# Mixing, sample attention, combination and projections of a gated decoder layer in one block, with the gate products placed between their steps

**Profiler page.** The page is one execution under the profiler, slowest core; times in us unless marked ns, Lnnn a source line. Parts: engine busy times, 40 slices in busy tenths (PEclk is TensorE's granted clock), DMA queues, the critical chain, the costliest instruction groups (busy, mean ns, idle before and its releaser), DMA issues. The chain is left out here.

```text
span 1743.4 us, 26471 instructions
## 1 busy us (share of the span) xinstructions
PE 1499.2 (86%) x8953; PEld 1326.3 (76%) x8954; DVE 943.1 (54%) x1030; ACT 784.1 (45%) x1005; POOL 377.9 (22%) x399
## 2 busy tenths in 40 slices
PE   5899999999846369999699449999999999999950
PEld 5898998999845269999588238888888888888830
DVE  4325216313453532131433658888886576679827
ACT  4228218218411131121311317878786566577813
POOL 0450270170330000000000343323232222222210
PEclk9999999999968779999899669999999999999975
DMA  6211321311235352111575229999997797699829
GB/s 196 68 59 46 95 68 38 116 48 63 85 102 152 50 182 67 61 43 49 161 259 183 64 77 332 365 370 380 384 384 274 291 339 251 259 366 373 316 104 352
DMA packets 175250, 325.71 MB, mean 187 GB/s; under 512 B 18015, under 2 KB 75233, under 8 KB 174665
## 3 DMA queue, kind: packets, MB, share of 16 engines
q1 hardware_dynamic: 164152, 306.36, 50.5%
q0 software_dynamic: 11024, 18.34, 2.9%
HBM read 298.16 MB, written 47.86 MB: 198 GB/s over the span
## 5 line engine op out<-in xcount | busy, mean ns | idle before, releaser
L1998 DVE TENSOR_TENSOR expert_lo<-expert_raw,expert_hi 128x2048 fp32r<-128x2048 f32 x186 | 417.2, 2294 | 80.7 <-ACT expert_hi L1849 80.7
L1849 ACT CAST expert_hi<-expert_raw 128x2048 fp32r<-128x2048 f32 x192 | 355.1, 1909 | 33.9 <-issue 17.0
L708 PE MATMUL psum<-w_hi,h_T_hi 128*128 128x256 f32 (+1 forms) x792 | 230.2, 291 | 4.3 <-DVE w_lo L564 2.4
L2089 PE MATMUL psum<-expert_hi,block_T_hi 128*128 128x512 f32 x576 | 228.1, 396 | 2.3 <-DVE block_T_lo L2011 2.3
L2089 PE MATMUL psum<-expert_hi,block_T_lo 128*128 128x512 f32 x576 | 225.0, 391 | 0.0
L2089 PE MATMUL psum<-expert_lo,block_T_hi 128*128 128x512 f32 x576 | 224.5, 390 | 0.0
L708 PE MATMUL psum<-w_hi,h_T_lo 128*128 128x256 f32 (+1 forms) x792 | 223.4, 282 | 0.0
L708 PE MATMUL psum<-w_lo,h_T_hi 128*128 128x256 f32 (+1 forms) x792 | 223.4, 282 | 0.0
L708 PEld LDWEIGHTS psum<-w_hi,h_T_hi 128*128 128x128 f32 (+1 forms) x792 | 141.3, 178 | 11.8 <-issue 6.4
L708 PEld LDWEIGHTS psum<-w_lo,h_T_hi 128*128 128x128 f32 (+1 forms) x792 | 141.4, 179 | 2.7
L708 PEld LDWEIGHTS psum<-w_hi,h_T_lo 128*128 128x128 f32 (+1 forms) x792 | 141.2, 178 | 2.9
(11 more groups left out here) (268 smaller groups left out, 2769.5 us busy)
## 6 DMA issues: line engine op xcount, KB each, us to landing
expert_raw<-in_w_gate_dram SPq DMA_DIRECT2D x64, 1024.0 KB, 8.9
expert_raw<-in_w_up_dram SPq DMA_DIRECT2D x64, 1024.0 KB, 7.1
expert_raw<-in_w_down_dram SPq DMA_DIRECT2D x64, 1024.0 KB, 8.4
w_raw<-in_w_in_dram SPq DMA_DIRECT2D x21, 1024.0 KB, 5.5
merged_T<-merged_T SPq DMA_DIRECT2D x8, 516.0 KB, 2.6
x_in<-in_x_prompt_dram SPq DMA_DIRECT2D x8, 512.0 KB, 4.9
cached_kv<-in_cache_kv_g_dram SPq DMA_DIRECT2D x2, 2048.0 KB, 8.3
w_raw<-in_w_o_dram SPq DMA_DIRECT2D x4, 1024.0 KB, 5.6
```

What stands on the lines that cost most here:

```text
L708: m = nc.tensor.matmul(dst, st, mv, start=(k == 0 and n == 0), stop=(k == KD - 1 and n == 2))
L1849: nc.scalar.copy(weh[:, u], wraw[:, SLOT[u]]).then_inc(s_uh[m], 1)
L1998: nc.vector.tensor_tensor(wel[:, u], wraw[:, SLOT[u]], weh[:, u].bitcast(F32), ALU.subtract).then_inc(s_ul[m], 1)
L2089: m = nc.tensor.matmul(bank(m_), x_, w_, start=(u == 0 and k == 0 and i == 0), stop=(u == 1 and k == 3 and i == 2))
```

**Old kernel.**

| what | us |
|---|---|
| median of 3 runs | 1748.6 (1746.73 to 1748.71) |
| the profiled execution | 1745.17 |
| its span, from the first to the last instruction | 1743.4 |
| PE busy | 1499.2 (86%) |
| DVE busy | 943.1 (54%) |
| ACT busy | 784.1 (45%) |
| POOL busy | 377.9 (22%) |
| granted TensorE clock, mean | 0.931 |

**Task.**

```python
h = rms_norm(x, norm1_g)
u, va, q, k, vb, gate_a, gate_b = input_projection(h, w_in, ...)   # gelu(u), LayerNorm(gelu(va)), rotary q and k
s_a = u * (tril(w_spatial) @ va_chunk + b_spatial)                 # chunks of 128 positions, 8 channel groups
outs, lses = dilated attention of 3 head groups (prompt: in blocks; sample: over the caches)
o_b = combine_by_denominator(outs, lses)                           # 3 records of each token weighted into one row of 256
merged = sigmoid(gate_a) * (s_a @ w_a_proj) + sigmoid(gate_b) * (o_b @ w_b_proj)
x = x + merged @ w_o
x = x + hierarchical_moe(rms_norm(x, norm2_g), ...)
y = rms_norm(x, final_norm_g)
```

**Patch.** Blocks 2, 3 and 4 become one block.

- All 48 gate groups are computed between the steps of mix, sample attention and combination: three ahead of the transposes of `w_spatial`, one behind them, one behind each mixing tile, two or three ahead of each sample group, one between its two transposes, two ahead of each tile's transposes (three at the last), and six at the end (`LAST`). Groups 0 to 11 use banks 2 and 3, the others 5 and 7. ACT copies every logit out, and stores three thirds at a time (516 KB, 16 stores) from its own queue.
- The 48 projection groups then follow one another with no gate product between them, in all eight banks; PE waits for the product of DVE eight groups back instead of two. The logits are loaded back for every chunk (16 loads of 516 KB on SP) and the sigmoid is taken in place.
- The mixing tiles are written over u (`s_a over u`), without a split; the split into `s_a_T_hi` and `s_a_T_lo` is done once for all tiles behind the last combination (two casts of ACT, two subtractions of DVE).
- The loads of the records move from SP's queue to POOL's. The loads and splits of gate chunks 2 to 7 move from block 4 into mix and attention.
- `merged_T` stays in SBUF, in the place of `h_T_hi`: its eight stores and nine loads go. All four `w_o` chunks are loaded and split during the projections, and the w_o block has only the split of the tiles of `merged_T` left at its start.
- The raw expert buffers move to the top of SBUF; the down halves of the first expert are loaded at the start of the routing block and no longer at tiles 4 and 5 of w_o.

The core of the diff:

```diff
+        MIX_FIRST, MIX_AFTER_T = range(0, 3), 3
+        MIX_STEP = [4 + t for t in range(NT)]
+        PRE = [range(12, 14), range(17, 20), range(23, 26)]
+        BETWEEN = [14, 20, 26]
+        POST = [range(15, 17), range(21, 23), range(27, 29)] + [range(29 + 2 * i, 31 + 2 * i) for i in range(5)] + \
+               [range(39, 42)]
+        LAST = range(42, NGS)
...
+            return bank((2, 3)[s % 2] if s < 12 else (5, 7)[s % 2])[:, 0:TC]
...
+        def gates(pe, steps):
+
+            for s in steps:
+                u, n, j = GS[s]
+                c, tok, col = NC1 + u, slice(j * TC, (j + 1) * TC), slice(n * P, (n + 1) * P)
+                pe.wait_ge(s_wl, c + 1)
+                if s >= 2:
+                    pe.wait_ge(s_gl, s - 1)
...
+                m.then_inc(s_gt, 1)
...
+        def gate_logits(act, steps):
+
+            for s in steps:
+                f, j = s // NTC, s % NTC
+                act.wait_ge(s_gt, s + 1)
+                if j == 0 and f >= 2:
+                    act.wait_ge(s_glo[f % 2], 16 * (f // 2))
+                nc.scalar.copy(glo[:, f % 2, j * TC:(j + 1) * TC], gate_bank(s)).then_inc(s_gl, 1)
+                if j == NTC - 1:
+                    act.wait_ge(s_gl, s + 1)
+                    nc.scalar.dma_start(gl_d[f], glo[:, f % 2]).then_inc(s_glo[f % 2], 16)
...
+            return bank((0, 1, 2, 3, 4, 6, 5, 7)[s % 8])[:, 0:TC]
...
+            return {1: 0, 2: 1, 4: 2, 6: 3}.get(u)
...
-                def load_records(t):
-                    if t >= 2:
-                        sp.wait_ge(s_oc, t - 1)
-                    sp.dma_start(cmb[:, t % 2], att_d[:, t * P:(t + 1) * P, :].rearrange("g t c -> t g c")) \
-                        .then_inc(s_cm[t % 2], 16)
...
                 load_group(0)
-                sp.dma_start(new[:], new_d.rearrange("n b c -> b n c")).then_inc(s_new, 16)
-                load_records(0)
-                load_records(1)
+                load_gate_chunk(sp, 2)
+                load_gate_chunk(sp, 3)
+                sp.wait_ge(s_vn, TILES)
...
+                load_gate_chunk(sp, 4)
...
                 for g in range(NG):
                     if g + 1 < NG:
                         load_group(g + 1)
-                    if g:
-                        load_records(g + 1)
                     sp.wait_ge(s_us, g + 1)
...
-                for t in range(NG + 1, NT):
-                    load_records(t)
+                    load_gate_chunk(sp, 5 + g)
+                load_unit(sp, 0)
                 sp.wait_ge(s_uso, 16 * 6 * NG)
...
+                sp.wait_ge(s_oc, TILES)
+                load_logits(0, 0)
+                load_logits(0, 1)
+                sp.wait_ge(s_wl, NCH - 1)
+                load_wo(0)
+                sp.wait_ge(s_wl, NCH)
+                load_wo(1)
+                for i in range(2):
+                    sp.wait_ge(s_glo[i], 16 * (NGS // NTC // 2))
+                for u in range(NU):
+                    if u + 1 < NU:
+                        sp.wait_ge(s_abl, u + 1)
+                        load_unit(sp, u + 1)
+                        load_logits(u + 1, 0)
+                        load_logits(u + 1, 1)
+                    if u in (3, 5):
+                        load_wo(2 + (u - 3) // 2)
...
+                pool.wait_ge(s_sa, TILES)
+                for t in range(NT):
+                    load_records(t)
+                    if t == 4:
+                        pool.wait_ge(s_ss, NG)
+                        pool.dma_start(new[:], new_d.rearrange("n b c -> b n c")).then_inc(s_new, 16)
...
+                        g, nk = t, CACHED[t]
+                        if t == 0:
+                            split_hi_chunk(act, 3)
+                        gate_logits(act, PRE[t])
+                        act.wait_ge(s_snm, g + 1)
+                        nc.scalar.activation(prs[:, 0:nk], prs[:, 0:nk], ACT.Exp, bias=sst[:, g, 0:1],
+                                             accum_out=sst[:, g, 1:2]).then_inc(s_sex, 1)
+                        if t:
+                            split_hi_chunk(act, 3 + t)
+                        gate_logits(act, [BETWEEN[t]])
+                        act.wait_ge(s_spv, g + 1)
+                        if g:
+                            act.wait_ge(s_uso, 16 * 6 * g)
+                        for half in range(2):
+                            m = nc.scalar.copy(us[:, 4 * half:4 * half + 4, :].rearrange("p b c -> p (b c)"),
+                                               psum[0:H, 2 * half:2 * half + 2, :].rearrange("p b c -> p (b c)"))
+                        m.then_inc(s_us, 1)
+                    n = 6 if t == NT else NG
+                    act.wait_ge(s_cdf, t + 1)
+                    nc.scalar.activation(wgt[0:r, 0:n], nrm[0:r, 0:n], ACT.Exp).then_inc(s_cw, 1)
+                    gate_logits(act, POST[t])
+                    if t in (3, 6):
+                        split_hi_chunk(act, 5 + t // 3)
...
+                        dve.wait_ge(s_mx, t + 1)
+                        if t >= 2:
+                            dve.wait_ge(s_sa, t - 1)
+                        link(nc.vector.tensor_tensor(mixt[:, t % 2], ps4, bsb[:], ALU.add))
+                        nc.vector.tensor_tensor(sa4, mixt[:, t % 2], sa4, ALU.mult).then_inc(s_sa, 1)
...
+                    if t in (5, 8):
+                        split_lo_chunk(dve, 6 + t // 8)
                     if t < NG:
                         group_scores(t)
                         group_max(t)
+                        if t == 0:
+                            split_lo_chunk(dve, 3)
+                        group_prob(t)
+                        if t:
+                            split_lo_chunk(dve, 3 + t)
...
+                gates(pe, LAST)
+                pe.wait_ge(s_sal, 2)
+                pe.wait_ge(s_us, NG)
                 for s, (u, n, j) in enumerate(GS):
                     tok, col = slice(j * TC, (j + 1) * TC), slice(n * P, (n + 1) * P)
-                    if s >= EARLY:
-                        pe.wait_ge(s_wl, NC1 + u + 1)
-                        pe.wait_ge(s_sg, s - 1)
-                        gate_product(s, bank(s % 2)[:, 0:TC])
                     pe.wait_ge(s_abl, u + 1)
-                    if s >= 2:
-                        pe.wait_ge(s_gp, s - 1)
+                    if s == 5:
+                        pe.wait_ge(s_ol, TILES)
+                    if s == 6:
+                        pe.wait_ge(s_gl, NGS)
+                    if s >= 8:
+                        pe.wait_ge(s_gp, s - 7)
```

More of the change, by code:

```diff
@@ L828, in build @@
-        glo_at = raw_at + 2 * KD * CW * 4 - 2 * TC * 4
-        glo = nc.alloc_sbuf_tensor_at("gate_logits_out", [P, 2, TC], F32, offset=glo_at)
[L831 to L840, removed]
-                gate_product(s, gate_bank(s))
@@ new lines, in load_gate_chunk, with gate_bank @@
+        def load_gate_chunk(sp, u):
+            c = NC1 + u
+            sp.wait_ge(s_wl, c - 1)
+            sp.dma_start(raw[:, c % 2], w_in_v[:, :, CHUNKS[c][2]:CHUNKS[c][2] + CW]).then_inc(s_w[c % 2], 16)
+        def gate_bank(s):
+            return bank((2, 3)[s % 2] if s < 12 else (5, 7)[s % 2])[:, 0:TC]
[6 more added lines that the diff above has]
+                    pe.wait_ge(s_gl, s - 1)
+                for k in range(KD):
+                    for i, (w_, x_) in enumerate(((wh, hh), (wh, hl), (wl, hh))):
+                        m = nc.tensor.matmul(gate_bank(s), w_[:, c % 2, k, col], x_[:, k, tok],
+                                             start=(k == 0 and i == 0), stop=(k == KD - 1 and i == 2))
+                m.then_inc(s_gt, 1)
@@ new lines, in _, with wo_hi @@
+                copy_o(NT)
+                gate_logits(act, LAST[0:1])
+                unit_hi(act, 0)
+                act.wait_ge(s_oc, TILES)
+                for half in range(2):
+                    nc.scalar.copy(sah[:, 2 * half:2 * half + 2, :], uT[:, 2 * half:2 * half + 2, :]).then_inc(s_sah, 1)
+                    gate_logits(act, LAST[1 + half:2 + half])
+                gate_logits(act, LAST[3:])
+                def wo_hi(c):
+                    act.wait_ge(s_wo[c % 2], 16 * (c // 2 + 1))
+                    nc.scalar.copy(woh[:, c], raw[:, c % 2]).then_inc(s_woh, 1)
@@ L1214, in _ @@
             @block.tensor
             def _(pe):
+                gates(pe, MIX_FIRST)
+                pe.wait_ge(s_mc, 16 * 8)
+                for g in range(8):
+                    m = nc.tensor.transpose(bank(6 + g // 4)[:, (g % 4) * P:(g % 4 + 1) * P], wsp[:, g, :], ident[:])
+                    if g % 4 == 3:
+                        m.then_inc(s_wsT, 1)
+                gates(pe, [MIX_AFTER_T])
+                pe.wait_ge(s_wsm, 2)
+                for t in range(NT):
+                    pe.wait_ge(s_vn, t + 1)
+                    if t >= 2:
+                        pe.wait_ge(s_sa, t - 1)
+                    for g in range(8):
+                        dst = bank(t % 2)[64 * (g % 2):64 * (g % 2) + 64, (g // 2) * P:(g // 2 + 1) * P]
```

(5 more changed lines are left out.)

651 lines of the change are left out of this document (255 added, 396 removed).

**After the run.** New time over old: 0.9354, so faster.

The changed kernel takes **1632.5 us** (1631.9 to 1634.2) against 1747.7 for the one before on the same chip: a ratio of **0.9354, 95% interval 0.9342 to 0.9365**. The forecast was 1640, its range 1628 to 1664.

What follows compares the result with a forecast made beforehand. PE bounds projections and w_o, while chains it waits for bound mix and attention. With 280.7 us of dense PE work, the first `x_mixed` comes 108.3 us earlier: 1745.2 - 108.3 = 1636.9, 1640 as a median, range 1628 to 1664.

Steps and rivals of the forecast that it cites:

- What bounds it: Projections and w_o bound by PE; mix and attention by chains of other engines, with 70 us of PE idle time.
- PE's work: PE's dense work in the new block, from gates to projections: 280.7 us, ending at 737.4 instead of 834.9.
- The pairs of transposes behind the combination: Nine pairs on PE at 2 x 0.28 us, 5.0 us in all, called an upper value.
- handovers: PE's loss between groups in the block: 2.1 us, bounded by 0 and twice that.
- The eight transposes of `w_spatial`: PE's transposes for mixing, at 0.28 us each: 2.2 us.
- The boundary: From PE's last projection matmul to its first w_o matmul: 3.8 us, then 2.6 for cast and subtraction; w_o at 743.8.
- the first tile: From PE's start of w_o to the first `x_mixed`: 12.5 us, between 10.9 and 14.7.
- The covers: PE's gate or projection work hides other engines' chains beside it, in mixing, combination, sample groups and projections.
- The thinnest: Sample groups: about 17 us of query-row load and DVE scores under some 19.5 us of PE work, 2.5 us spare.
- The rival on transfers: Attention's added loads slow landings to 20 us, opening holes of 8 to 24 us: about 1652, 1648 to 1664; chance 0.20.
- Behind the block: After the first `x_mixed` nothing should change; the down halves' load is covered by 16 us against 12.4 to land.
- The step from the profiled time to the median: The profiled execution, 1745.17, lay 3.4 us below the median of 1748.6; so 1636.9 became 1640.

Runs made afterwards that it cites:

- e2: Against the changed kernel, gate groups 29 to 41 moved from ahead of combined tiles 3 to 8 to behind the combination; ratio 0.9564.
- e3: Against the changed kernel, gate groups 4 to 11 moved from behind each mixing tile to behind all eight tiles; ratio 0.9416.
- e4: Against the changed kernel, the gate group between each sample group's two transposes moved behind the sample group; ratio 0.9400.
- e10: Against the changed kernel, one gate group instead of three ahead of the scores of sample groups 1 and 2, the others behind the combination; ratio 0.9440.
- e8: Against the changed kernel, all gate groups use one bank at a time, so PE waits for ACT's copy of every group; ratio 0.9512.

**Why the prediction was right.**

- **What bounds it.** Right: PE is dense over the whole block, at 1.00. The kernels with gates taken away show the reason: e2, e3, e4 and e10 each bring a chain back, and their blocks are 38.1, 9.9, 6.4 and 13.5 us longer (each alone; they need not add). No run takes out by itself the stay of `merged_T` in SBUF, the single split of s_a or the two block boundaries that went; their share of the 109.8 us is not shown.
- **PE's work.** 280.7 us were forecast, 276.3 came (454.93 to 731.24). Four terms were mis-sized. The pairs of transposes behind the combination cost 0.24 each instead of 0.56, read from ACT's gate copies in the combination, two gate groups and one pair apart, beside two copies in `LAST`, one gate group apart:

```profile
597.43 0.45 ACT L941 COPY gate_logits_out<-psum 128x344 f32<-128x344 f32 x1 [3.33 <-PE psum L930]
...
605.21 0.45 ACT L941 COPY gate_logits_out<-psum 128x344 f32<-128x344 f32 x1 [3.34 <-PE psum L930]
...
655.63 0.45 ACT L941 COPY gate_logits_out<-psum 128x344 f32<-128x344 f32 x1 [3.33 <-PE psum L930]
...
659.40 0.45 ACT L941 COPY gate_logits_out<-psum 128x344 f32<-128x344 f32 x1 [3.32 <-PE psum L930]
```

  7.78 less 2 x 3.77 is 0.24; 3.77 / 24 is 0.157 a matmul, nearly the 0.158 that was forecast. Since 0.157 is also the distance of two matmuls inside a group, handovers cost nothing, instead of 2.1. The eight transposes of `w_spatial` take 0.79 from the first of them to the next gate matmul, instead of 2.2:

```profile
466.33 1.04 PE L1326 MATMUL psum<-ident,w_spatial_rows 128*128 128x128 f32 x8
467.12 0.40 PE L930 MATMUL psum<-h_T_hi,w_hi 128*128 128x344 f32 x1
```

  A mixing tile costs more, 5.00 less 3.77 = 1.23 instead of 0.99:

```profile
471.04 1.09 PE L1337 MATMUL psum<-w_spatial_T,va 128*64 128x128 f32 x16
...
476.04 1.09 PE L1337 MATMUL psum<-w_spatial_T,va 128*64 128x128 f32 x16
```

  So 2.9, 2.1 and 1.4 us too much stood against 1.9 too little, which makes the 4.4 but for 0.1. The errors were sizes of small terms; that the work was dense was right.
- **The boundary.** 6.4 us forecast to PE's w_o, 5.2 measured; the first tile 12.5 forecast, 13.7 measured, because the first 5.3 us of w_o run at the lower clock. That the sum, 18.9, comes out as forecast is luck: two errors of 1.2 cancel.
- **The start.** 1.8 us lie ahead of the block. The prediction had no term for it. It is not put down to the change: some of the kernels made from the changed one start the block as late as the kernel before (e4 at 457.19), though nothing ahead of it was edited.
- **The covers.** All held. The thinnest was put at 2.5 us and was 3.2 and 3.7. The records and the query rows landed faster than in the earlier trace rows (7.5 against 12.7 us, 10.7 against 12.4), under a DMA share of 0.5 to 0.6 in all stretches but one (issues of the block: KB each, median us to landing):

```profile
gate_logits<-gate_logits_out ACTq DMA_DIRECT2D x16, 516.0 KB, 2.8
...
records<-att_records POOLq DMA_DIRECT2D x8, 396.0 KB, 7.5
sample_q_rows<-sample_qkv SPq DMA_DIRECT2D x3, 1024.0 KB, 10.7
```

  The rival on transfers was wrong in the landings, not in what they would cost: e10 shows that two holes, of 4.2 and 5.1 us, lengthen the block by 13.5, where the prediction had 16 for two of 5.
- **Behind the block.** Routing to the end took 764.9 in both, so the moved down halves are hidden, as argued. The 1.1 us lost in the stretch before lie behind the last `x_mixed`, 11.2 us ahead of routing's first row instead of 10.1. The prediction had nothing there, and no run shows why.

The forecast was 7.5 us too slow: 4.4 in PE's work and 1.8 at the start are the larger part. The step from the profiled time to the median was put at 3.4 us and was 0.7, which is 2.7 more; the 1.1 ahead of routing and 0.3 of rounding go the other way.

**What to carry to other kernels.**

Where one stretch is dense on an engine and its neighbours are chains that it waits in, sum the engine's own work over all of them: if every chain can be given a piece of that work just longer than itself, the sum is the time. Here it came within 4.4 of 280.7 us from durations of the old trace. Check each cover against the chain that it hides, since a cover that is too short can cost more than its shortfall: in e10 the waits were 9.3 us and the block 13.5 longer, with a slower clock behind the holes. Taking work out of a dense stretch also takes out what covered the lumps and stops of its helpers; give those lumps buffers (here eight banks, 9 us) in the same step.

**What was not expected of the hardware.**

- The clock stayed up through many short pauses and fell with a few longer ones: 35 pauses of 0.55 us on average, each behind a gate group, left it at 1.00 (e8). In e3 six pauses of 0.6 to 1.6 us, each behind one or two mixing tiles, went with 0.73 in their stretch. The two cases differ in the pauses and in the work between them, and no run says which of the two decides:

```profile
470.00:495.00 25.00, 18.52 (x164) 16.11 (x163) 12.55 (x16) 0.90 (x2) 19.39 (x14) 0.73 0.35 121
```

- In the changed kernel one idle time of 5.2 us ahead of w_o was followed by 5.3 us at the lower level:

```profile
736.50:741.70 5.20, 5.20 (x12) 4.10 (x13) 1.06 (x1) 0.91 (x1) 0.00 (x0) 0.50 0.94 270
```

- PE's first gate matmul came at 454.5 to 455.1 in eight profiles and at 456.7 to 457.7 in five, behind the same work. The two kernels that were profiled twice kept their group. PE's waits in the input projection differ by a part of this (4.3 to 4.6 us in the first group, 5.8 in the second, from 40 to 80). What in a kernel decides this stays open; it is some 2 us in any comparison across the two groups.
